# A bidirectional gated recurrence layer: keys transposed by DMA, tokens prepared a job earlier, the gate's sum on GpSimd

### What does this kernel compute?

```python
shift, scale, gate = jnp.split(jax.nn.silu(c) @ w_ada[l] + b_ada[l], 3, axis=-1)
h  = rmsnorm(x, norm_w[l]) * (1.0 + scale[:, None]) + shift[:, None]
hc = rmsnorm(xc, norm_w[l]) * (1.0 + scale_c) + shift_c      # context tokens
p, pc = h @ w_in[l], hc @ w_in[l, :, :HG_COLS]
qc, vc, kcf, gcf, kcb, gcb = hgrn_prep(pc[..., :HG_COLS], lb_f, lb_b)
oc, s_f, s_b = bidir_scan(qc, kcf, kcb, vc, gcf, gcb, s0, s0)
q, v, kf, gf, kb, gb = hgrn_prep(p[..., :HG_COLS], lb_f, lb_b)
o, _, _ = bidir_scan(q, kf, kb, v, gf, gb, s_f, s_b)
y = jnp.concatenate([hgrn_out(o, ...), conv_branch(p[..., HG_COLS:], ...)], -1) @ w_out[l]
x = x + gate[:, None] * y
return rmsnorm(x, final_norm_w)
```

### What was edited?

The four transposes of a job's keys on TensorE and VectorE's copy of them out of PSUM are replaced by one DMA transpose on SyncE's queue, into a ring of three buffers. The PSUM bank that this frees holds every second job's values, and in stage C a fifth bank joins the ring. Token transposes of the jobs begin one job later, and the squares and scalings stand four jobs before them and not three; token loads are issued at set jobs among the key transposes. The weights of the backward gate are loaded in two halves to other homes. GpSimd multiplies the eight blocks of the gate's weights by the conditioning vector and adds them up in slots 1 to 3; TensorE sums the one result over the partitions with a matrix of ones at the end of slot 3. The gate's bias is loaded at the start of stage C.

```diff
-        xT_at = {p: 2 + 4 * (p - 1) if p < 8 else 28 for p in range(1, NPREP)}
-            sq_at[p] = [xT_at[p] - 3 + i // 2 for i in range(prep_tiles[p])]
+        xT_at = {p: 3 + 4 * (p - 1) if p < 8 else 29 for p in range(1, NPREP)}
+        sq_at = {p: [xT_at[p] - 4 + i // 2 for i in range(prep_tiles[p])] for p in range(1, NPREP)}
+        load_at = {3: 1, 4: 6, 5: 10, 6: 14, 7: 18, 8: 22}
...
+            for n in range(NJ):                       # stageP_sp
+                N = jobs[n][3]
+                e.wait_ge(S["v_kh"], n + 1)
+                if n >= 3:
+                    e.wait_ge(S["p_P"], n - 2)
+                e.dma_start(out=kts[n % 3][:, 0:N // 128, :], in_=khat[n % 3][:, 0:N], transpose=True).then_inc(S[f"d_kP{n % 3}"], 16)
+                for p in load_at:
+                    if load_at[p] == n:
+                        for i in range(prep_tiles[p]):
+                            load_xt(tile0[p] + i)
-        def job_keysT(e, n):
...
         def job_outer(e, n):
-            e.wait_ge(S["v_kt"], n + 1)
+            e.wait_ge(S[f"d_kP{n % 3}"], 16 * (n // 3 + 1))
...
-                if n >= 2:
-                    job_keysT(e, n - 2)
...
-        PRJ = pb[0:4]
+        PRJ = pb[0:5]
...
-            def gate_ada(j):
+            def gate_sum():
+                e.wait_ge(S["g_of"], 1)
+                e.wait_ge(S["g_ga"], 2 * KD - 1)
                 for hf in range(NHALF):
-                    mm = e.matmul((AT if hf == 0 else OO)[:, :], lhsT=screp[:, j, :], rhs=wga[j][:, hf * HALF:(hf + 1) * HALF],
-                                  start=(j == 0), stop=(j == KD - 1))
+                    mm = e.matmul((AT if hf == 0 else OO)[:, :], lhsT=onesf, rhs=wga[0][:, hf * HALF:(hf + 1) * HALF],
+                                  start=True, stop=True)
...
+            def gate_sums(j):                         # stageC_pool
+                if j == 0:
+                    e.tensor_scalar(out=wga[0], in0=wga[0], scalar1=sc2[:, 0, 0:1], scalar2=0.0, op0=ALU.mult, op1=ALU.add).then_inc(S["g_ga"], 1)
+                else:
+                    e.tensor_scalar(out=wga[j], in0=wga[j], scalar1=sc2[:, j, 0:1], scalar2=0.0, op0=ALU.mult, op1=ALU.add).then_inc(S["g_ga"], 1)
+                    e.wait_ge(S["g_ga"], 2 * j)
+                    e.tensor_tensor(out=wga[0], in0=wga[j], in1=wga[0], op=ALU.add).then_inc(S["g_ga"], 1)
...
+                if s == 1:
+                    e.memset(onesf, 1.0).then_inc(S["g_of"], 1)
+                    e.wait_ge(S["d_ga"], 16 * KD)
+                if 1 <= s <= 3:
+                    for j in range(3 * s - 3, min(3 * s, KD)):
+                        gate_sums(j)
```

More of the change, by code:

```diff
@@ L56, in build @@
     with ExitStack() as es:
-        names = """d_lbl d_misc d_fw d_c d_ss0 d_ss1 d_ss2 d_ss3 d_ga d_gb d_ktF d_ktG d_x0 d_x1 d_x2 d_x3 d_x4 d_x5 d_x6 d_x7 d_x8 d_x9 d_x10 d_x11 d_sa0 d_sa1 d_sa2 d_sa3
-            d_pa0 d_pa1 d_pa2 d_pa3 d_pa4 d_pa5 d_pa6 d_pa7 d_zb
+        names = """d_lbl d_misc d_misc2 d_fw d_c d_ss0 d_ss1 d_ss2 d_ss3 d_ga d_gb d_ktF d_ktG d_kP0 d_kP1 d_kP2 d_x0 d_x1 d_x2 d_x3 d_x4 d_x5 d_x6 d_x7 d_x8 d_x9 d_x10 d_x11 d_sa0 d_sa1 d_sa2 d_sa3
+            d_pa0 d_pa1 d_pa2 d_pa3 d_pa4 d_pa5 d_pa6 d_pa7 d_zb0 d_zb1
             d_wh0 d_wh1 d_wc0 d_wc1 d_wo0 d_wo1 d_wo2 d_wo3 d_xr0 d_xr1 d_xr2 d_out0 d_out1 d_out2
             g_const g_ones v_lb a_lb a_c v_c p_ada v_row p_mT v_mod a_sqx a_ln a_rstd g_xs p_xT a_ev v_ev
-            p_z a_sg p_v v_v a_f v_E g_cy v_kh p_kT v_kt p_P v_S v_rep p_ga v_gate
+            p_z a_sg p_v v_v a_f v_E g_cy v_kh p_P v_S g_ga g_of p_ga v_gate
             p_gt p_g p_z0 p_z1 p_q p_h p_v2 p_cg p_one p_bg p_PF p_PG p_AT p_o p_out
@@ L96, in build @@
         junk = sb(stP, "junk", [128, D], BF16)
-        khat = [sb(stP, f"khat{i}", [128, 512], BF16) for i in range(3)]
+        khat = [sb(stP, f"khat{i}", [128, 512], BF16) for i in range(2)]
         kts = [sb(stP, f"kts{i}", [128, 4, 128], BF16) for i in range(2)]
-        vt2 = sb(stP, "vt2", [128, 4, 128], BF16)
+        gb16 = gate_bc[:].bitcast(BF16)
+        vt2 = gb16[:, 0:512].rearrange("p (a b) -> p a b", b=128)
+        khat.append(gb16[:, 512:1024])
+        kts.append(gb16[:, 1024:1536].rearrange("p (a b) -> p a b", b=128))
         carry = sb(stP, "carry", [128, NH])
@@ L105, in build @@
         ones512 = W[:, 3076:3332].bitcast(BF16)
-        vt = [W[:, 3332 + 256 * i:3588 + 256 * i].bitcast(BF16).rearrange("p (a b) -> p a b", b=128) for i in range(2)] + [vt2[:]]
-        wzb = W[:, 4 * D:8 * D].bitcast(BF16).rearrange("p (h j c) -> p h j c", h=NH, j=KD)
+        vt = [W[:, 3332 + 256 * i:3588 + 256 * i].bitcast(BF16).rearrange("p (a b) -> p a b", b=128) for i in range(2)] + [vt2]
+        wzb_sb = [W[:, 6 * D:8 * D].bitcast(BF16), hTp[0][:].rearrange("p j t -> p (j t)")]
+        wzb = [w.rearrange("p (h j c) -> p h j c", h=4, j=KD) for w in wzb_sb]
         preps = [("pre", 3), ("pre", 2), ("own", 3), ("pre", 1), ("own", 2), ("pre", 0), ("own", 1), ("ctx", 0), ("own", 0)]
@@ L118, in build @@
         set_of = {0: [0, 1, 2, 3], 1: [4, 5, 6, 7], 2: [8, 9, 10, 11], 3: [0, 1, 2, 3], 4: [4, 5, 6, 7], 5: [8, 9, 10, 11],
-                  6: [0, 1, 2, 3], 7: [4, 5], 8: [6, 7, 0, 1]}
+                  6: [0, 1, 2, 3], 7: [4, 5], 8: [6, 7, 8, 9]}
         home = [set_of[p][i] for p in range(NPREP) for i in range(prep_tiles[p])]
@@ L124, in build @@
         last_at = [max([prep_of[y] for y in range(xi) if home[y] == home[xi]], default=-1) for xi in range(NT)]
-        xT_at = {p: 2 + 4 * (p - 1) if p < 8 else 28 for p in range(1, NPREP)}
-        sq_at = {}
-        for p in range(1, NPREP):
-            sq_at[p] = [xT_at[p] - 3 + i // 2 for i in range(prep_tiles[p])]
-        sq_at[7] = [xT_at[7] - 3] * 2
-        sq_at[8] = [25, 25, 27, 27]
+        xT_at = {p: 3 + 4 * (p - 1) if p < 8 else 29 for p in range(1, NPREP)}
+        xT_per = {p: 2 if p < 7 else 4 if p == 7 else 3 for p in range(1, NPREP)}
+        sq_at = {p: [xT_at[p] - 4 + i // 2 for i in range(prep_tiles[p])] for p in range(1, NPREP)}
         rstd_at = {p: max(sq_at[p]) for p in sq_at}
+        load_at = {3: 1, 4: 6, 5: 10, 6: 14, 7: 18, 8: 22}
         ssq = sb(stP, "ssq", [128, NT]); rstd = sb(stP, "rstd", [128, NT])
@@ L158, in xT_groups @@
             for p in range(1, NPREP):
-                per = 4 if preps[p][0] == "ctx" else 2
-                out += [(p, j) for j in range(KD) if xT_at[p] + j // per == n]
+                out += [(p, j) for j in range(KD) if xT_at[p] + j // xT_per[p] == n]
             return out
@@ L211, in stageP_sp @@
             load_ss(2)
+            load_ss(3)
             load_xt(0)
-            load_ss(3)
+            load_ss(4)
+            load_xt(1)
+            load_ss(5)
             e.dma_start(out=lbl[:].rearrange("p a b c -> p (a b c)"), in_=lbl_d[:, :]).then_inc(S["d_lbl"], 16)
-            e.dma_start(out=onw[:], in_=onw_d[:, :]).then_inc(S["d_misc"], 16)
-            e.dma_start(out=convw[:].rearrange("p a b -> p (a b)"), in_=convw_d[:, :]).then_inc(S["d_misc"], 16)
             e.dma_start(out=normw[:], in_=normw_d[:, :]).then_inc(S["d_misc"], 16)
@@ L218, in stageP_sp @@
             e.dma_start(out=badafm[:], in_=badafm_d[:, :]).then_inc(S["d_misc"], 16)
-            load_xt(1)
             load_xt(2)
+            load_ss(6)
             load_xt(3)
[L222 to L226, removed]
-        def job_keysT(e, n):
[L229 to L236, removed]
+            load_ss(7)
@@ new lines, in stageP_sp @@
+            for p in (1, 2):
+                for i in range(4):
+                    load_xt(tile0[p] + i)
+            e.dma_start(out=onw[:], in_=onw_d[:, :]).then_inc(S["d_misc2"], 16)
+            e.dma_start(out=convw[:].rearrange("p a b -> p (a b)"), in_=convw_d[:, :]).then_inc(S["d_misc2"], 16)
+            for n in range(NJ):
[7 more added lines that the diff above has]
+                        for i in range(prep_tiles[p]):
+                            load_xt(tile0[p] + i)
@@ L245, in job_outer @@
                 closes = i == N // 128 - 1 and k == NBP and h % 4 == 3
-                mm = e.matmul(bank[:, (h % 4) * 128:(h % 4 + 1) * 128], lhsT=kts[n % 2][:, i, :], rhs=vt[vidx(n) % 3][:, i, :],
+                mm = e.matmul(bank[:, (h % 4) * 128:(h % 4 + 1) * 128], lhsT=kts[n % 3][:, i, :], rhs=vt[vidx(n) % 3][:, i, :],
                               start=opens, stop=closes)
@@ L296, in stageP_pe @@
                     e.wait_ge(S["v_ev"], 4 * NPREP)
-                    e.wait_ge(S["d_zb"], 16)
+                if d == 1 and h % 4 == 0:
+                    e.wait_ge(S[f"d_zb{h // 4}"], 16)
                 if n >= 2:
@@ L302, in stageP_pe @@
                         e.wait_ge(S["a_ev" if j % 2 == 0 else "v_ev"], j // 2 + 1)
-                    mm = e.matmul(pb[n % 2][:, 0:N], lhsT=wpa[:, h, 0, j, :] if d == 0 else wzb[:, h, j, :], rhs=hT[:, j, 0:N],
```

(62 more changed lines are left out.)

### What does the profiler show before the change?

One profiled execution on the slowest core, in us unless ns is written; L12 is line 12 of the kernel. 1 busy time (PEld: TensorE's weight loads), 2 busy tenths in 40 slices (PEclk: granted clock), 3 DMA queues, 4 the chain that ended last, 5 costly groups with the idle time before them and its releaser, 6 DMA issues.

```text
span 1000.7 us, 22191 instructions; the slowest of 8 cores (995.4 to 1000.7 us)
## 1 busy us (share of the span) xinstructions
PE 932.1 (93%) x6880; PEld 541.1 (54%) x6880; DVE 671.6 (67%) x1188; ACT 555.9 (56%) x920; POOL 400.1 (40%) x549
## 2 busy tenths in 40 slices
PE   6779999979989999999999999999999999799996
PEld 1157777757745545555555555555555555344442
DVE  0046766656865668888888888888888888534533
ACT  1266766673455546666766666666666666312222
POOL 0223222320013236455464555546455464434342
PEclk9889999998999999999999999999999999899999
DMA  8997265390050015216025134043043035624442
GB/s 259 288 238 164 86 134 132 54 169 2 2 173 7 7 22 79 39 22 111 13 36 92 18 61 68 17 65 59 18 70 54 17 65 90 142 85 142 144 148 105
DMA packets 63122, 87.47 MB, mean 87 GB/s; under 512 B 37536, under 2 KB 37536, under 8 KB 62112
## 3 DMA queue, kind: packets, MB, share of 16 engines
q1 hardware_dynamic: 48208, 56.69, 19.6%
q0 software_dynamic: 14800, 29.36, 18.4%
HBM read 98.62 MB, written 8.39 MB: 107 GB/s over the span
## 4 chain that ended last, share of the span: by engine, by line
PE 84%; POOL 4%; ACT 3%; DMA 3%; issue 2%; DVE 2%; SPq 1%; ACTq 0%; DVEq 0%; POOLq 0%
PE pb L639 44%; PE pb L780 11%; PE pb L748 6%; PE pb L321 5%; PE pb L303 4%; PE pb L254 2%; POOL s_xt L479 2%; PE pb L264 2%; DMA s_W<-w_ss 2%; PE pb L668 1%; PE pb L632 1%; DMA s_wpa<-w_pa 1%; ACT s_junk L337 1%; PE pb L657 1%; POOL s_W L479 1%
## 5 line engine op out<-in xcount | busy, mean ns | idle before, releaser
L639 PE MATMUL pb<-s_hT_own,s_wc 128*128 128x512 bf16 x1024 | 238.8, 381 | 1.8 <-DVE s_gate_bc L988 1.8
L639 PE MATMUL pb<-s_hT_own,s_wh 128*128 128x512 bf16 x1024 | 235.8, 379 | 0.0
L639 PEld LDWEIGHTS pb<-s_hT_own,s_wc 128*128 128x128 bf16 x1024 | 98.0, 98 | 109.8 <-issue 6.4
L639 PEld LDWEIGHTS pb<-s_hT_own,s_wh 128*128 128x128 bf16 x1024 | 97.7, 98 | 106.7
L1183 POOL TENSOR_SCALAR s_acc<-s_u,s_convw 128x512 f32<-128x512 f32 x32 | 22.9, 716 | 183.3 <-PE pb L692 170.3
L780 PE MATMUL pb<-s_hT_own,s_ymixT 128*128 128x512 bf16 x384 | 89.5, 382 | 2.0 <-POOL s_ymixT L1140 0.9
L321 PE MATMUL pb<-s_wpa,s_hTp 128*128 128x128 bf16 x1024 | 69.6, 232 | 0.0
L303 PE MATMUL pb<-s_hTp,s_wpa 128*128 128x512 bf16 x256 | 62.3, 387 | 7.2 <-DMA s_wpa<-w_pa 7.1
L1115 POOL TENSOR_SCALAR s_SpF<-s_UF,s_rF 128x128 bf16<-128x128 f32 x120 | 44.7, 373 | 58.4 <-DVE s_UF L926 55.9
L321 PEld LDWEIGHTS pb<-s_wpa,s_hTp 128*128 128x128 bf16 x1024 | 67.1, 105 | 1.2 <-issue 0.6
L748 PEld LDWEIGHTS pb<-s_wh,s_hT_own 128*128 128x128 bf16 x1024 | 60.9, 99 | 11.4 <-issue 4.1
(11 more groups left out here) (159 smaller groups left out, 1871.3 us busy)
## 6 DMA issues: line engine op xcount, KB each, us to landing
s_wh<-w_hd POOLq DMA_DIRECT2D x8, 1280.0 KB, 12.2
s_wc<-w_cv POOLq DMA_DIRECT2D x8, 1024.0 KB, 10.2
s_W<-w_ss SPq DMA_DIRECT2D x7, 1024.0 KB, 16.6
s_xt<-x_pre SPq DMA_DIRECT2D x12, 512.0 KB, 17.3
s_xt<-x_own SPq DMA_DIRECT2D x12, 512.0 KB, 7.8
s_wc<-x_own SPq DMA_DIRECT2D x11, 512.0 KB, 3.7
out<-s_wc SPq DMA_DIRECT2D x11, 512.0 KB, 2.6
s_wpa<-w_pa POOLq DMA_DIRECT2D x8, 512.0 KB, 11.6
```

Of the source, the lines that this page charges most:

```text
L639: mm = e.matmul(bank[:, :], lhsT=w[:, j, :], rhs=hT_own[:, b, j, :], start=(j == 0), stop=(j == KD - 1))
```

### How fast was the old version?

| | |
|---|---|
| time, median of 3 runs | 1007.65 us (1003.02 to 1125.46) |
| profiled execution | 1001.74 us, its span 1000.7 us |
| TensorE busy / chain of waits | 93% of the span / 84% of the chain |
| VectorE, ScalarE, GpSimd busy | 67%, 56%, 40% |
| preparation stage | about 74 us (first job) to 284 us |
| DMA share, 50 to 75 us / 200 to 225 us | 1.02 / 0.95 |
| stage C's key transposes by DMA, issue to landing | 2.4 us median, 14.4 us at most (the one issued while the gate's weights loaded) |
| gate weights (8 of 512 KB) | issued from 283.9 us on, DMA busy until about 300 us |
| value matmuls of a job in the chain | 1.79 us, 2.63 to 3.36 us right after some of the waits |

### What happened to the run time?

The kernel now needs 1.7% more time.

The changed kernel takes 1020.99 us (median; 1005.51 us before in the same comparison): 1.0173 times as long, 95% interval 1.0131 to 1.0214. The medians are over all runs, the ratio over the fast ones alone: of each kernel one run of four was slow (1125.46 and 1136.24 us), with one die at a lower granted clock. It was forecast at 971 us, so even the direction was wrong.

What follows compares the result with a forecast made beforehand. The prediction took TensorE to bound both changed places (93% busy over the span, 84% of the chain of waits). Its terms summed as 1005 - 35 + 4 - 2, about 972 us; it predicted 971 us, range 952 to 993 us.

Steps and rivals of the forecast that it cites:

- Taking the transposes from TensorE: Preparation stage: four key transposes per job leave TensorE, some 0.38 us of 0.55 us each, about 15 us over 48 jobs.
- the likeliest case: Whole kernel: preparation stage about 35 us shorter, perhaps 4 us lost to the gate, 2 us gained at the end: 971 us.
- the strongest way to the other side: Key transposes queue behind 2 MB of tokens, eight waits of some 5 us, late GpSimd 10 us: about 1015 us; slower 0.05.
- jobs behind a wait run slower: Preparation stage: value matmuls behind waits for GpSimd's scaling took 2.6 to 3.4 us against 1.8; another 5 us to gain.
- Preparing the tokens one job earlier: Preparation stage: removes nearly all of the 17.3 us in which TensorE's token transposes waited for GpSimd's scaling.
- The term for slow matmuls: Preparation stage: another 5 us saved because value matmuls no longer run slower behind waits for GpSimd's scaling.
- the gate's sum on GpSimd: Slots 1 to 3: TensorE saves 12 us, GpSimd gets 27 us, pushing slots 2 to 4 back: zero, perhaps 4 us lost.
- The fifth bank: Stage C: a fifth projection bank may give 2 us at the end.

### Why was the prediction wrong?

**The main cause.** The change hands each job's keys to a DMA transpose, and TensorE waited 31.5 us for these transposes. 17.6 us of that lie between 125 and 230 us, where weights are loaded from GpSimd's queue, 6.9 us among the loads of the first jobs and 7.1 us in the short context jobs (256 tokens and not 512). With the keys alone put back on TensorE the kernel took 1001.07 us, 0.9961 of the kernel before, against 1.0173 with them on the DMA: 21 us. With the four loads of stage C's weights moved out of the jobs, the waits for keys between 125 and 230 us fell from 17.6 to 2.4 us.

**Taking the transposes from TensorE was to save 15 us.** The direction was right and the size was not. The prediction counted 0.38 us of the 0.55 us between the start of a group of transposes and the next projection. In the one job that it read, these 0.55 us hold 0.16 us of issue and 0.17 us in which the value matmuls before were still ending. The next job of the kernel before shows what a group costs:

```profile
84.42 0.39 PE L235 MATMUL pb<-s_ident_b,s_khat 128*128 128x128 bf16 x4
84.64 1.89 PE L303 MATMUL pb<-s_hTp,s_wpa 128*128 128x512 bf16 x8
```

A group of four holds TensorE for 0.22 us, one of two for 0.11 us (268.42 to 268.53 us): 32 x 0.22 + 16 x 0.11 = 8.8 us. So 31.5 us of waits were bought with 8.8 us of work. The stage by windows adds up: with the keys on the DMA it is 22.9 us longer, 31.5 us of these waits, 4.0 us less of others, 8.8 us of transposes saved and 4.2 us of that lost again because the other matmuls ran slower (TensorE's busy time fell by 4.6 us only).

**The step that failed: the likeliest case had no wait for the transposes at all.** Its sum gives their landing (the time from issue to completion) no price. The prediction saw late landings only as the strongest way to the other side, and put them down to 2 MB of tokens ahead in the same queue. It gave 1015 us for that way; its terms, eight waits of 5 us and 10 us more for the gate on top of 972 us, make 1022 us. That either is near the measured time is luck, for the cause was another.

The table of the kernel before misled here: it says that the transpose with the longest landing, 14.4 us, was issued while the gate's weights loaded. The trace says otherwise. The transpose behind the gate's eight loads in SyncE's own queue, issued at 294.5 us, landed after 6.4 us. The 14.4 us belong to one issued at 859.5 us, beside a load from GpSimd's queue and behind four in its own. Of stage C's 64 transposes 15 took 8.6 to 14.4 us, each with a load from GpSimd's queue beside it. One of them, in the kernel before (591 to 595 us):

```profile
s_wh<-w_hd POOLq DMA_DIRECT2D x1, 1280.0 KB, 11.7
s_kt<-s_kh SPq DMA_TRANSPOSE x1, 10.2
```

In stage C they cost TensorE one wait of 1.3 us. In the preparation stage they cost far more. The stretch from 143 to 158 us of the changed kernel has one load of a head's weights on GpSimd's queue (q0):

```profile
q0 software_dynamic: 633, 1.29, 62.8%
q1 hardware_dynamic: 392, 0.10, 5.2%
...
s_wh<-w_hd POOLq DMA_DIRECT2D x1, 1280.0 KB, 13.6
s_kts<-s_khat SPq DMA_TRANSPOSE x2, 13.5
s_gate_bc<-s_gate_bc SPq DMA_TRANSPOSE x1, 11.1
```

The transposes' queue (q1) moved 0.10 MB and used 5% of the engines' time, yet three transposes took 11 to 14 us to land, about as long as the load beside them. A packet of the weights takes 0.628 x 16 x 15 / 633 = 0.24 us, one of q1 0.03 us. From 153 to 158 us, with both queues at work, they moved about as many packets each:

```profile
q0 software_dynamic: 323, 0.65, 95.7%
q1 hardware_dynamic: 351, 0.09, 14.0%
```

A transpose of a long job has 544 small packets (one alone, 241 to 246 us), 34 on each of 16 engines if they are spread evenly. If every one of them lets one packet of weights go first, that is 34 x 0.27 = 9 us: an estimate that fits the time from 151 us to the landing at 160.6 us, though the order of the packets was not tested by a run of its own. It does not explain all of the 14.0 us: the transpose was issued at 146.6 us, and between 149 and 151 us the trace has 156 packets of the load and none of q1. Why it began so late stays open.

The Trainium skill's page "DMA: Bandwidth & Descriptors", in "Queues, rings and completion order", says that each DMA engine takes turns between the queues that have work, one packet at a time. This trace agrees, as far as counts can: 323 packets of the one queue and 351 of the other from 153 to 158 us, and 323 and 324 from 220 to 224 us. Whether the page and the profile mean the same by a packet no run here shows.

A landing of 14.0 us in this stretch ended in a wait of 7.7 us, so about 6 us were free of cost. Landings of 2.5 us without a load beside them fit in long jobs. In the short context jobs they did not always: seven waits from 262 to 292 us, with no weights loading (DMA share 0.16 from 250 to 275 us), make 7.1 of the 31.5 us.

**That jobs behind a wait run slower was right, and it worked against the change.** The wait of 6.86 us at 98 us was followed by value matmuls of 3.62 us instead of 1.95. The mean granted clock of the stage was 0.94 before, 0.91 after and 0.96 with the keys on TensorE: of the two levels, 1.2 and 2.4 GHz, the changed kernel spends more of the stage at the lower. That is the 4.2 us above. The prediction counted this as a gain from waits that go, and not as a cost of waits that come.

**Preparing the tokens one job earlier was to remove 17.3 us of waits and 5 us of slow matmuls.** The waits for scaled tokens went, from 17.3 to 1.0 us, but with keys and gate put back the kernel took 996.0 us, 0.9923 of before: 8 us gained, not 22. The term for slow matmuls was about right: the same 2,081 matmuls of the stage kept TensorE busy for 192.4 us and not 196.6, at a granted clock of 0.96 and not 0.94. But TensorE's idle time in the stage fell only from 23.8 to 17.9 us, since the wait for the heads' first weights grew by 4 us and the waits for evictions of the tokens by 5 us. That these were hidden behind the removed wait is argued, not tested. The stage became 10.9 us shorter, and 3.4 us were lost again before slot 4, where TensorE waited 4.3 us for a key transpose of stage C behind the gate's weights.

**That the gate's sum on GpSimd gains nothing and may lose 4 us** was right, with its mechanism. It cost 4 us (keys on TensorE, with and without it) to 5 us (keys on the DMA); the intervals of the two pairs touch or overlap, but the traces say the same, 3.7 and 5.5 us from the last outer product to slot 4. TensorE's share fell from about 14 us to 1.9 us, and the stretch up to slot 4 (slots 0 to 3, the first of stage C) still took 77.8 us against 72.2. VectorE's largest wait from 295 to 375 us of the changed kernel says why:

```profile
DVE s_UF L916 <- POOL s_SpF L1106: 24.4, 4, 11.0
```

Against 0.8 us before, and 1.2 us with the sum back on TensorE, VectorE waits 24.4 us for the scaled states that stand behind the multiplications and additions in GpSimd's order; ScalarE then waits 25.8 us for VectorE's scans (4.9 us before), and TensorE 9.1 us for ScalarE to free a bank.

**The fifth bank was to give 2 us at the end.** No gain shows: from slot 4 to the end the kernel before took 645.0 us and the one with only the tokens earlier 645.2 us.

### What carries over to other kernels?

Work moved from a busy engine to the DMA must be priced with its landing in the stretch where it runs, beside the loads that run there: here 2.4 us idle became 8 to 14 us beside one weight load, and about 6 us were free. Such landings can stand in the trace of the kernel before already, as they did here; look at the longest ones and what runs beside them, not at the median. Compare the slack of the consumer with the loaded landing, and leave small, often repeated transfers on the engine if they cost it only 0.2 us each. Moving the large loads out of the way removes the waits, but needs a place where the loads themselves are not waited for: moved behind the jobs, they cost 12.6 us at the start of stage C, and the kernel took 1030.23 us (one run). An engine with 40% load (GpSimd) may still be the wrong place for a sum if others wait for what stands behind it in its order.

### What did the runs show of the hardware that was not expected?

A load on one queue slows a small transfer on another far more than their bytes suggest: transposes that took 5% of the engines' time landed after 11 to 14 us, and at a median of 2.5 us once the four weight loads were moved away. Token loads right ahead in the same queue, 2 MB in four transfers, held a transpose up less: with the weights late, the two behind the loads of 152 us landed after 6.2 and 2.5 us:

```profile
s_xt<-x_own SPq DMA_DIRECT2D x4, 512.0 KB, 6.4
s_kts<-s_khat SPq DMA_TRANSPOSE x2, 4.3
```
